# Moving the gate shares of a mixture-of-experts router from GpSimd to VectorE, and spreading the output projection's weight splits over one more step

**Trace summary.** How to read it: one execution, slowest core, us unless ns; L and a number is a source line. 1 busy time by engine, 2 the same in 40 slices (tenths; PEclk the granted TensorE clock), 3 DMA queues, 4 the chain that set the end, 5 groups by cost and what they waited for, 6 DMA issues and landing times. The chain is left out here.

```text
span 1069.1 us, 14977 instructions
## 1 busy us (share of the span) xinstructions
PE 952.4 (89%) x5010; PEld 786.0 (74%) x5010; DVE 848.0 (79%) x1198; ACT 658.9 (62%) x940; POOL 274.5 (26%) x323
## 2 busy tenths in 40 slices
PE   4999899989999999999249998989999999999940
PEld 4989677768888888887149996777788888888830
DVE  8867657879898989897595676486998989899936
ACT  5345431368888888887344454224888888888822
POOL 1223533344111111200171236231511121111005
PEclk9999889899999999999659998898999999999985
DMA  9423610789999999996550336138999999999514
GB/s 355 163 101 124 249 49 21 275 295 343 366 363 368 363 362 372 364 339 252 195 206 3 102 130 242 49 126 313 355 359 370 373 361 364 364 369 359 204 58 180
DMA packets 117116, 272.77 MB, mean 255 GB/s; under 512 B 8912, under 2 KB 11208, under 8 KB 117038
## 3 DMA queue, kind: packets, MB, share of 16 engines
q1 hardware_dynamic: 97408, 231.75, 59.9%
q10 hardware_dynamic: 9822, 24.48, 6.6%
q0 software_dynamic: 9824, 15.78, 4.0%
HBM read 266.51 MB, written 25.92 MB: 274 GB/s over the span
## 5 line engine op out<-in xcount | busy, mean ns | idle before, releaser
L1274 DVE TENSOR_TENSOR w_lo<-ring,w_hi 128x1024 fp32r<-128x1024 f32 x256 | 303.9, 1239 | 40.8 <-ACT w_hi L1670 38.2
L1670 ACT ACTIVATE w_hi<-ring 128x1024 fp32r<-128x1024 f32 x256 | 261.0, 1060 | 51.1 <-PE PS L944 27.0
L909 PE MATMUL PS<-w_hi,x_hi 128*128 128x512 f32 x512 | 164.5, 403 | 3.2 <-ACT w_hi L1670 3.0
L914 PE MATMUL PS<-w_lo,x_hi 128*128 128x512 f32 x512 | 163.4, 401 | 2.4 <-DVE w_lo L1274 2.4
L909 PE MATMUL PS<-w_hi,x_lo 128*128 128x512 f32 x512 | 161.7, 397 | 1.5 <-DVE x_lo L1264 1.5
L1281 DVE TENSOR_TENSOR w_lo<-ring,w_hi 128x1024 fp32r<-128x1024 f32 x128 | 155.7, 1223 | 8.9 <-ACT w_hi L1683 7.0
L1683 ACT ACTIVATE w_hi<-ring 128x1024 fp32r<-128x1024 f32 x128 | 134.8, 1059 | 28.6 <-PE PS L914 28.6
L1965 POOL DMA_INDIRECT M<-xs,idx x30 | 51.7, 1722 | 254.6 <-PE PS L890 228.6
L914 PEld LDWEIGHTS PS<-w_lo,x_hi 128*128 128x128 f32 x512 | 96.7, 190 | 27.0 <-DVE w_lo L1274 4.9
L909 PEld LDWEIGHTS PS<-w_hi,x_lo 128*128 128x128 f32 x512 | 97.3, 190 | 24.5 <-DVE x_lo L1264 1.9
L909 PEld LDWEIGHTS PS<-w_hi,x_hi 128*128 128x128 f32 x512 | 95.0, 191 | 24.5 <-issue 2.0
(11 more groups left out here) (219 smaller groups left out, 1647.4 us busy)
## 6 DMA issues: line engine op xcount, KB each, us to landing
ring<-in_w_gate SPq DMA_DIRECT2D x32, 2048.0 KB, 15.4
ring<-in_w_up SPq DMA_DIRECT2D x32, 2048.0 KB, 16.3
ring<-in_w_down SPq DMA_DIRECT2D x32, 2048.0 KB, 15.8
ring<-in_w_in SPq DMA_DIRECT2D x8, 2048.0 KB, 15.1
ring<-in_w_out SPq DMA_DIRECT2D x4, 2048.0 KB, 7.8
M<-in_cache_k ACTq DMA_DIRECT2D x8, 512.0 KB, 3.3
M<-in_cache_v ACTq DMA_DIRECT2D x8, 512.0 KB, 5.8
M<-ys ACTq DMA_DIRECT2D x4, 1024.0 KB, 6.0
```

Of the source, the lines that this page charges most:

```text
L909: pe.matmul(PS[:, n, :], x[:, c:c + P], w_hi[j][:, k * 512:(k + 1) * 512], start=(j == 0 and k == 0 and x is x_hi[par]), stop=False)
L914: mm = pe.matmul(PS[:, n, :], x_hi[par][:, c:c + P], lo[:, k * 512:(k + 1) * 512], start=False, stop=(j == 3 and k == 1))
L1274: dve.tensor_tensor(lo, w, w_hi[j][:, :].bitcast(F32), ALU.subtract).then_inc(up_lo, 1)
L1670: act.activation(w_hi[j][:, :], quarter(3 * par + n, j)[0], ACT.Copy).then_inc(up_hi, 1)
```

**Timings so far.**

| | before |
|---|---|
| median of three runs | 1068.97 us (1065.25 to 1070.91) |
| profiled execution: time / span | 1070.91 us / 1069.1 us |
| TensorE busy (PE) | 952.4 us, 89% |
| VectorE busy (DVE) | 848.0 us, 79% |
| ScalarE busy (ACT) | 658.9 us, 62% |
| GpSimd busy (POOL) | 274.5 us, 26% |
| mean granted clock of TensorE | 0.937 |

**Reference program.**

```python
def merge_and_residual(h, attn_out, pool_out, w_out_l, g, b):
    mix = jnp.concatenate([attn_out.reshape(B, T, ATTN_WIDTH), pool_out], axis=-1)
    return layer_norm(ALPHA * h + jnp.einsum('bte,ed->btd', mix, w_out_l), g, b)

def moe_ffn(h, router_w, router_b, w_gate_l, w_up_l, w_down_l):
    probs = jax.nn.softmax(xf @ router_w)
    sel = (probs + router_b).reshape(-1, N_EXPERT_GROUPS, EXPERTS_PER_GROUP)
    group_score = jnp.sum(lax.top_k(sel, TOP_K)[0], axis=-1)
    ...                                    # best group, then its top two experts: e_idx
    gate = jnp.take_along_axis(probs, e_idx, axis=1)
    gate = gate / jnp.sum(gate, axis=-1, keepdims=True)
    ...
    for e in range(N_EXPERTS):
        hid = jax.nn.silu(xf @ w_gate_l[e]) * (xf @ w_up_l[e])
        y = y + combine[:, e:e + 1] * (hid @ w_down_l[e])
    return y
```

**Change tried.**

`share` goes from GpSimd to VectorE: five operations in place of nine, for tile n - 1 between its `seat` and the next tile's `choose`, and for the last tile in the first expert's pair; the semaphore `shared` and two of the four `ex` buffers go away. `WO_AT` spreads the four quarters of the second half of the output weights over steps 11 to 14 (steps 12, 13, 13, 14 before), and ScalarE makes the high parts at the start of the same step, where it made them at the end of the step before. TensorE runs nine products of the first tile's second half (`out_part(l, 0, (4, 5, 6), halves=(1,), first=True)`) in step 13, where it ran them after the loop.

```diff
--- before
+++ after
...
@@ -356,7 +354,7 @@
                     w_lo[:, c:c + CH].rearrange("p (k n) -> p k n", k=KT)[:, k, :])
 
         WO_ORDER = (2, 3, 0, 1)
-        WO_AT = {6: [(0, 2)], 7: [(0, 3)], 8: [(0, 0)], 9: [(0, 1)], 12: [(1, 2)], 13: [(1, 3), (1, 0)], 14: [(1, 1)]}
+        WO_AT = {6: [(0, 2)], 7: [(0, 3)], 8: [(0, 0)], 9: [(0, 1)], 11: [(1, 2)], 12: [(1, 3)], 13: [(1, 0)], 14: [(1, 1)]}
 
         def wo_count(l, half, quarter):
             return 8 * l + 4 * half + WO_ORDER.index(quarter) + 1
@@ -776,8 +774,10 @@
                         out_part(l, 0, (4, 5, 6), halves=(0,), first=True)
                     if j == 13:
                         pe.wait_ge(xo_lo, xo_count(l, "heads01"))
-                        pe.wait_ge(wo_lo_done, wo_count(l, 0, 0))
+                        pe.wait_ge(wo_lo_done, wo_count(l, 0, 1))
                         out_part(l, 0, (0, 1), halves=(0,))
+                        pe.wait_ge(wo_lo_done, wo_count(l, 1, 3))
+                        out_part(l, 0, (4, 5, 6), halves=(1,), first=True)
                     if 3 <= j < 15:
                         av(l, j - 3)
                     h = j // 3
@@ -796,11 +796,8 @@
                         o_turned(l, j - 4)
                 if l == 1:
                     av(l, 11)
-                pe.wait_ge(wo_lo_done, wo_count(l, 1, 3))
-                out_part(l, 0, (4, 5, 6), halves=(1,), first=True)
-                pe.wait_ge(wo_lo_done, wo_count(l, 1, 0))
+                pe.wait_ge(wo_lo_done, wo_count(l, 1, 1))
                 out_part(l, 0, (0, 1), halves=(1,))
-                pe.wait_ge(wo_lo_done, wo_count(l, 1, 1))
                 pe.wait_ge(xo_lo, xo_count(l, "pool3"))
                 out_part(l, 0, (2, 7))
                 pe.wait_ge(xo_lo, xo_count(l, "frames0"))
@@ -1176,7 +1173,7 @@
 
                 j = order(LN1[l])[n]
                 p = slice(0, TN[j])
-                e = ex[n][p]
+                e = ex[n % 2][p]
                 dve.wait_ge(lg_ps, 4 * l + n + 1)
                 dve.tensor_reduce(negmax[p, j:j + 1], PS[p, 4, 0:NE], X, ALU.max, negate=True).then_inc(lg_max, 1)
                 dve.wait_ge(ex_done, 4 * l + n + 1)
@@ -1206,6 +1203,17 @@
                     then(dve.tensor_tensor(vals[p, j, :, NE * h:NE * h + NE], oh[p, j],
                                            rows[:, :, h:h + 1].broadcast_to([TN[j], 2, NE]), ALU.mult))
 
+            def share(l, n):
+
+                j = order(LN1[l])[n]
+                p = slice(0, TN[j])
+                then(dve.tensor_tensor(wide2[p], oh[p, j], ex[n % 2][p].unsqueeze(1).broadcast_to([TN[j], 2, NE]),
+                                       ALU.mult))
+                then(dve.tensor_reduce(pick[p], wide2[p], X, ALU.add))
+                then(dve.tensor_reduce(psum[p, 0:1], pick[p], X, ALU.add))
+                then(dve.reciprocal(psum[p, 1:2], psum[p, 0:1]))
+                then(dve.tensor_scalar(gates[p, j, :], pick[p], psum[p, 1:2], None, ALU.mult))
+
             def seat(l, n):
 
                 j = order(LN1[l])[n]
@@ -1301,6 +1309,7 @@
                     split_up(i, 0, 1, range(4))
                     if first and seated:
                         count_rounds(l)
+                        share(l, len(order(LN1[l])) - 1)
                     if not first:
                         split_down(i - 1, 1, range(3))
                     gated(i, 0)
@@ -1413,6 +1422,7 @@
                     ln_h_shift(q, n)
                     if n >= 1:
                         seat(l, n - 1)
+                        share(l, n - 1)
                     choose(l, n)
                 seat(l, len(tiles) - 1)
                 moe_round(l, rb, 0, True)
@@ -1434,7 +1444,6 @@
                     y = yb[j][0:n]
                     h = H[0:n, j, :]
                     if j == 0:
-                        dve.wait_ge(shared, 4 * l + len(order(LN1[l])))
                         dve.wait_ge(h_scaled, l + 1)
                         dve.wait_ge(y_scaled, 4 * l + 1)
                         then(dve.tensor_tensor(h, h, y[:, 0, :], ALU.add))
@@ -1516,7 +1525,6 @@
 
                 y = yb[j][0:TN[j], 0, :]
                 act.wait_ge(y_in[j], 16 * (l + 1))
-                act.wait_ge(shared, 4 * l + len(order(LN1[l])))
                 act.activation(y, y, ACT.Copy, scale=gates[0:TN[j], j, 0:1]).then_inc(y_scaled, 1)
 
             def proj(l, m):
@@ -1774,6 +1782,8 @@
                             if POS[m] + 3 < 16:
                                 w_split(l, rb, POS[m] + 3)
                             proj(l, m)
+                    for half, part in WO_AT.get(j, ()):
+                        wo_split(l, rb, half, part)
                     if 3 <= j:
                         squared(l, j - 3)
                     if h < HEADS:
@@ -1789,8 +1799,6 @@
                         load_ck(l, h + 1)
                     if 4 <= j:
                         mixed(l, j - 4)
-                    for half, part in WO_AT.get(j + 1, ()):
-                        wo_split(l, rb, half, part)
                     if j == 10:
                         xo_split(l, "pools", ("pm", 2))
                     elif j == 11:
@@ -1822,7 +1830,7 @@
                         xo_split(l, "meta", ("o", 12))
                     p = slice(0, TN[j])
                     act.wait_ge(lg_max, 4 * l + n + 1)
-                    act.activation(ex[n][p], PS[p, 4, 0:NE], ACT.Exp, bias=negmax[p, j:j + 1],
+                    act.activation(ex[n % 2][p], PS[p, 4, 0:NE], ACT.Exp, bias=negmax[p, j:j + 1],
                                    accum_out=esum[p, j:j + 1]).then_inc(ex_done, 1)
                 k_stored(l)
                 moe_round(l, rb, 0, True)
@@ -1965,23 +1973,6 @@
                 pool.indirect_dma_start(xg[e % 2], None, xs, bass.IndirectOffsetOnAxis(ap=idx[:, 0, e:e + 1], axis=0),
                                         bounds_check=last_row, oob_is_err=False).then_inc(xg_in[e % 2], 16)
 
-            def share(l, n):
-
-                j = order(LN1[l])[n]
-                p = slice(0, TN[j])
-                pool.wait_ge(mask_done, 4 * l + n + 1)
-                then(pool.tensor_tensor(wide_p[p], oh[p, j], ex[n][p].unsqueeze(1).broadcast_to([TN[j], 2, NE]),
-                                        ALU.mult))
-                for m in (8, 4, 2):
-                    then(pool.tensor_tensor(wide_p[p, :, 0:m], wide_p[p, :, 0:m], wide_p[p, :, m:2 * m],
-                                            ALU.add))
-                then(pool.tensor_tensor(pick_p[p], wide_p[p, :, 0], wide_p[p, :, 1], ALU.add))
-                then(pool.tensor_tensor(psum_p[p], pick_p[p, 0:1], pick_p[p, 1:2], ALU.add))
-                then(pool.tensor_tensor(psum_p[p], psum_p[p], half[p, 0:1], ALU.pow))
-                then(pool.tensor_tensor(psum_p[p], psum_p[p], psum_p[p], ALU.mult))
-                pool.tensor_tensor(gates[p, j, :], pick_p[p], psum_p[p].broadcast_to([TN[j], 2]), ALU.mult
-                                   ).then_inc(shared, 1)
-
             def rows_out(l, n):
                 j = order(LN1[l])[n]
                 pool.wait_ge(h_done, ln_count(LN1[l], n))
@@ -2001,8 +1992,6 @@
                     gather(e)
                 if first:
                     h_prepared(l)
-                    pool.wait_ge(shared, 4 * l + len(order(LN1[l])) - 1)
-                    share(l, len(order(LN1[l])) - 1)
                 for e in range(NE):
                     if e + 4 < NE:
                         pool.wait_ge(xt_ps, E0 + e + 3)
@@ -2054,7 +2043,6 @@
                         pool.wait_ge(cv_used, HEADS * (l + 1))
                         pool.memset(M[:, 0:2048], 0.0).then_inc(xg_zero, 1)
                     if n >= 1:
-                        share(l, n - 1)
                         rows_out(l, n - 1)
                 rows_out(l, len(tiles) - 1)
                 pool.wait_ge(xg_zero, l + 1)
```

More of the change, by code:

```diff
@@ L235, in program @@
         oh = N[:, 2652:2780].rearrange("p (t k e) -> p t k e", t=4, k=2)
-        ex = [N[:, 172 + 16 * i:188 + 16 * i] for i in range(4)]
-        wide_p = N[:, 236:268].rearrange("p (k e) -> p k e", k=2)
-        pick_p, psum_p = N[:, 268:270], N[:, 270:271]
+        ex = [N[:, 16 * i:16 * i + 16] for i in range(2)]
         sel, t0, wide2 = N[:, 32:48], N[:, 48:64], N[:, 64:96].rearrange("p (k e) -> p k e", k=2)
@@ L320, in program @@
         rank_moved = sem("rank_moved")
-        seat0_done, shared = sem("seat0_done"), sem("shared")
+        seat0_done = sem("seat0_done")
         pool_past_wait = sem("pool_past_wait")
```

**Effect.** Run time went up by 0.81%.

| | before | after |
|---|---|---|
| median | 1068.95 us (1065.25 to 1073.66, 9 runs) | 1078.54 us (1073.47 to 1081.29, 9 runs) |
| ratio to before | | 1.0081, 95% interval 1.0058 to 1.0103 |
| profiled execution: span | 1069.1 us | 1078.4 us |
| TensorE's mean granted clock | 0.937 | 0.927 |

A forecast was written before the change was run, and what follows sets the result against it. It took TensorE to set the pace at the end of attention and VectorE in the routing. About 4 us gained less 2.3 us for the shares gave about 2 us less of 1069: 1067 us, 8 times in 10 between 1060 and 1074.

The forecast's parts named there:

- the output projection gains, 1 to 2.5 us a layer: End of attention, paced by TensorE: moving nine of 33 products into step 13 saves 1 to 2.5 us from each layer.
- The price of the nine products: Output projection: nine products at the mean of the 33, 0.28 us each, 2.6 us, if TensorE has idle time in step 13.
- The wait in step 13: TensorE's 2.14 us wait for heads 0 and 1 shortens by about 1 us, as ScalarE makes a quarter less just before.
- More if the fuller step keeps the clock up: Step 13 of attention: the gain exceeds 1 to 2.5 us a layer if more products there keep TensorE's clock up.
- The shares: about 2.3 us forecast: Routing, paced by VectorE: five added operations, 1.1 us a tile, cost 1.3 us in layer 0 and 1 us in layer 1.
- The strongest way to the other side: Steps 6 to 9: VectorE stalls on ScalarE's high parts, 1 us each, both layers, about 1075 us; slower by over 0.5%: 0.15.

**Why the prediction was wrong.**

**The main cause.** The slowdown, 0.81% with the whole change and 0.72% with the output weights' part alone, comes from one wait of TensorE (the output weights' part is the change with the shares left on GpSimd). The change gathered the waits behind the attention loop into a single one for the last quarter of the output weights and put it ahead of six products that need only the quarter before it. That last quarter's low part comes late (143.4 us in layer 0's profile), and with nine products moved into the loop nothing was left to do until then: TensorE stood 2.03 us in layer 0 and 2.55 us in layer 1, and ran the first 12 and 13 products behind the pauses at half clock, 0.43 us apart where 0.23 us is usual, about 12 x 0.2 = 2.4 us more in layer 0. With the output weights' part alone and only that wait put behind the six products, the ratio to the kernel before was 0.9991 (0.9959 to 1.0024) in place of 1.0072 (1.0045 to 1.01); with the last quarter made one step earlier instead it was 0.9979 (0.9948 to 1.001). In the rows of these two kernels the first tile's last product ended 10.3 us after the loop in layer 0 and 9.9 us after it in layer 1 with the wait ahead of the six products, and 6.5 and 7.0 us after it with the wait behind them. That is 6.6 of the 8.7 us between the two ratios (0.0081 x 1070). Both repairs were run with the output weights' part alone; the whole change with the wait moved was not run.

Half clock at this place is not the pause's mark alone. The kernel before ran the first seven products behind the loop of layer 0, and six in layer 1, at half clock with no pause ahead of them; its clock had fallen in step 13, while products ran (its TensorE timeline, layer 0):

```profile
132.79 0.39 PE L753 MATMUL PS<-wo_hi,XOhi 128*128 128x512 f32 x1
...
133.33 0.63 PE L755 MATMUL PS<-wo_hi,OTlo 128*128 128x512 f32 x1
...
143.61 0.39 PE L755 MATMUL PS<-wo_hi,D4lo 128*128 128x512 f32 x1
```

So the timed runs show that the place of the wait makes the loss; how much of it is half clock differs from profile to profile (7 to 13 products behind a pause of over 2 us).

**The step that failed: "the output projection gains, 1 to 2.5 us a layer".** It took the end of attention as bound by TensorE's own 33 products, so that nine fewer would end it sooner. It had read that TensorE ran them without a break, and not why: the weights' parts that they need came just ahead of them. Before the change the last quarter's low part was finished at 141.1 us (139.89 + 1.22), after the loop's end at 140.2 us, and fifteen products stood before the wait for it. Moving nine of them away and joining the last two waits left none. The prediction never asked when the 24 remaining products may start. The row of VectorE before the change:

```profile
139.89 1.22 DVE L1076 TENSOR_TENSOR w_lo<-ring,wo_hi 128x1024 fp32r<-128x1024 f32 x1
```

The price of the nine products was taken at the mean of the 33, 0.28 us each and 2.6 us in all. That mean mixes both clocks: the first nine of the 33 took 3.65 us as they ran, seven of them at half clock, and nine at full clock take 9 x 0.23 = 2.1 us.

**What held of that step, and by luck.** The wait in step 13 did shorten by 1 us (2.14 to 1.11 us), but not for the reason given, that ScalarE makes one quarter less ahead of heads 0 and 1. The low part that TensorE waits for there came no earlier. GpSimd finished it at 131.94 us before the change and at 131.86 us after it (GpSimd's timelines, before and after):

```profile
129.83 2.11 POOL L1949 TENSOR_TENSOR OTlo<-M,XOhi 128x768 fp32r<-128x768 f32 x1 [3.81 <-ACT XOhi L1645]
...
130.05 1.81 POOL L1957 TENSOR_TENSOR OTlo<-M,XOhi 128x768 fp32r<-128x768 f32 x1 [2.99 <-ACT XOhi L1653]
```

What ScalarE saved was used up, as VectorE made a low part of the weights for 2.91 us ahead of the scores of step 11, and these started at 126.25 us in place of 125.08 us. TensorE came to the wait later, at 130.80 us in place of 129.86 us: behind those late scores, and with seven of the nine products of step 12 at half clock, where it was two before. With the wait for the last quarter behind the six products, the first residual starts 1.65 us earlier than before the change in layer 0, and layer 1 takes 2.0 us less up to its own, both inside the forecast 1 to 2.5 us. But that isn't shown to come from the moved products: with all nine run after the loop again and the rest of the output weights' part as changed, the same gains were 1.49 and 2.4 us, in a profile where none of the 33 products ran at half clock. In the time no gain is seen (0.9991 and 1.0024); in the profile with the wait moved the routings gave 1.6 and 1.4 us of it back.

**"More if the fuller step keeps the clock up": only up to the loop's end.** In layer 0 TensorE's granted clock was 0.81 from 132 to 141 us where it was 0.56 before the change, and 0.69 from 141 to 152 us, behind the new pause, where it was 0.89. With the last quarter made a step earlier, so that no pause for it stood behind the loop, all 24 products ran at full clock in layer 0 and took 5.8 us, where the changed kernel's took 8.4 us.

**The shares: about 2.3 us forecast, 1.9 us in the rows and none in the time.** With the shares alone on VectorE the index came 1.0 us later in layer 0 and 0.9 us later in layer 1, counted from the first residual: 0.3 us before each middle choice, 1.1 us before the last one, of which TensorE's queue took up 0.5 to 0.7 us. Yet that kernel took 0.998 of the time before (0.9955 to 1.0005). In its profile 2.0 us came back where the experts of layer 0 are combined: VectorE's first multiply-add took 1.28 us in place of 3.25 us, as it now started just ahead of the GpSimd addition beside it and not behind its start. Both profiles with shares on VectorE have the short one, all seven without them the long one; why the shares turn that order round was not found. Another 3.5 us of that profile came in layer 1's attention, where no product behind the loop ran at half clock.

**The strongest way to the other side.** It named slower with about 1075 us, but by VectorE's stalls in steps 6 to 9, 1 us each. So its number came near the measured time by another route. VectorE did wait for high parts there, 1.1 to 2.9 us at a time, but mostly in place of waits for TensorE that it had before: by step 10 the scores came some 0.3 us later in either layer. The kernel before with ScalarE's high parts alone at the start of the same step took 1.0001 of the time (0.9969 to 1.0033).

**What stays open.** In the profile of the changed kernel layer 1's routing lost 5.0 us, most of it at half clock (its last logits took 3.57 us in place of 1.93 us). The shares don't bring that by themselves: with them alone the logits took 1.93 us, and with the shares on GpSimd 3.56 or 3.57 us in three kernels and 1.93 us in four. It differed from profile to profile, and one profile of each kernel doesn't say how often it comes with which. The kernels with the wait moved or the last quarter made earlier kept no loss in the time (0.9991 and 0.9979), so the timed runs show no loss of the output weights' part beside that wait. Why the clock fell in step 13 of the kernel before, with products running, was not found.

**What to carry to other kernels.**

When work is moved ahead of a point, look at what the work that stays still waits for: the moved piece may have been what hid a late input. Put each wait right before the first instruction that uses what it waits for; two waits joined into one stall everything in between (here 0.8% of a kernel for a wait six products too early). Price a stall of TensorE as the pause and what half clock the trace shows behind it (in layer 0 of the changed kernel 2.03 us and some 2.4 us).

**What the runs showed of the hardware.**

Pauses of TensorE behind the loop cost more than their length. After the four pauses of 2.02 to 2.55 us there (two in the changed kernel, two with the output weights' part alone) the granted clock was at its lower level (1.2 of 2.4 GHz), and the products started 0.43 us apart for 3.5 to 6.1 us before they were back at 0.23 us. After pauses of 0.45, 1.00 and 1.30 us at the same place they ran at full clock; after one of 1.73 us six ran at half clock. A pause alone doesn't tell the clock behind it, though: in step 13 of the kernel before, products ran at full clock after a pause of 2.14 us, and then at the lower level from 133.3 to 143.4 us, with no wait over 0.26 us in between. The Trainium skill, "TensorE: Matmul & The Clock Gate", section "What's actually happening", says that the throttled clock is the default and that activity releases it; the rise behind the pauses agrees, with these numbers.

VectorE and GpSimd shut each other out. A low part of the weights (two inputs in SBUF) took 2.91 us beside GpSimd's subtraction of 2.73 us, which had started first, and 1.23 us elsewhere. The multiply-add of the combining took 3.25 us where GpSimd's addition had started 0.39 us ahead of it. It took 1.28 us where it started 0.17 us ahead of GpSimd's, which then took 3.33 us in place of 2.56 us (VectorE and GpSimd, the kernel before and then the one with the shares alone on VectorE):

```profile
529.08 3.25 DVE L1443 SCALAR_TENSOR_TENSOR H<-M,gates,H 128x1024 f32<-128x1024 f32 x1
528.69 2.56 POOL L1897 TENSOR_TENSOR H<-H,M 128x1024 f32<-128x1024 f32 x1 [11.38 <-ACT M L1520]
...
530.52 1.28 DVE L1453 SCALAR_TENSOR_TENSOR H<-M,gates,H 128x1024 f32<-128x1024 f32 x1
530.69 3.33 POOL L1906 TENSOR_TENSOR H<-H,M 128x1024 f32<-128x1024 f32 x1 [12.03 <-ACT M L1529]
```

VectorE and GpSimd in the changed kernel, layer 0, step 11, from their two timelines:

```profile
122.52 2.73 POOL L1957 TENSOR_TENSOR D4lo<-DD,XOhi 128x1200 fp32r<-128x1200 f32 x1 [0.85 <-ACT XOhi L1653]
125.22 1.20 POOL L1964 TENSOR_SCALAR N<-N 128x1 f32<-128x1 f32 x1
```

```profile
123.42 2.91 DVE L1073 TENSOR_TENSOR w_lo<-ring,wo_hi 128x1024 fp32r<-128x1024 f32 x1 [1.02 <-ACT wo_hi L1647]
126.25 0.67 DVE L1093 SCALAR_TENSOR_TENSOR N<-CT,PS 128x512 f32<-128x512 f32 x1
```

VectorE's operation ends 1.1 us after GpSimd's does, and GpSimd's next one, on a single column, lasts until VectorE is done (1.20 us, where it takes 0.23 us alone). The Trainium skill, "SBUF — State Buffer", section "SBUF: two separate sides", tells of one port pair that the two share as an exclusive lock held for a whole instruction, for a VectorE operation with two SBUF inputs too; the trace agrees, with these numbers. Here the collisions with the weights' low parts were not the loss: in the kernel with the last quarter made a step earlier they stayed, and it took 0.9979 of the time before.
